# Two decoder layers: layers written out, layer normalisation split between VectorE and ScalarE, last products ordered by columns

**Trace summary.** The page is one execution under the profiler, slowest core; times in us unless marked ns, Lnnn a source line. Parts: engine busy times, 40 slices in busy tenths (PEclk is TensorE's granted clock), DMA queues, the critical chain, the costliest instruction groups (busy, mean ns, idle before and its releaser), DMA issues.

```text
span 1950.7 us, 41638 instructions
## 1 busy us (share of the span) xinstructions
PE 1912.2 (98%) x14552; PEld 1713.1 (88%) x14552; DVE 1421.8 (73%) x2405; ACT 910.3 (47%) x1416; POOL 363.8 (19%) x266
## 2 busy tenths in 40 slices
PE   8989999999999999999999899999999999999998
PEld 7779999999998888888787799999999988888886
DVE  7978997577778888544588789975777788884445
ACT  6445454444444444444364454544444444444443
POOL 0000000000004444444300000000000044444443
PEclk9999999999999999999999999999999999999999
DMA  6244556554545455655452445565454545547553
GB/s 228 90 150 154 181 175 202 164 169 154 169 158 166 162 161 172 236 184 192 142 173 91 161 143 183 173 204 168 155 169 155 171 154 170 163 161 245 185 191 109
DMA packets 90502, 328.44 MB, mean 168 GB/s; under 512 B 10049, under 2 KB 10561, under 8 KB 90177
## 3 DMA queue, kind: packets, MB, share of 16 engines
q1 hardware_dynamic: 87264, 316.71, 50.0%
q10 hardware_dynamic: 3168, 10.89, 1.6%
HBM read 324.41 MB, written 3.15 MB: 168 GB/s over the span
## 4 chain that ended last, share of the span: by engine, by line
PE 91%; DVE 4%; issue 3%; ACT 1%; DMA 1%; DVEq 0%; POOL 0%; SPq 0%; ACTq 0%; POOLq 0%
PE bank L1140 15%; PE bank L1141 14%; PE bank L1142 14%; PE bank L1155 13%; PE bank L1157 13%; PE bank L1156 13%; PE bank L1377 5%; DVE conv_acc L734 1%; PE bank L1222 1%; PE bank L1347 1%; DVE lo L665 0%; DVE residual L699 0%; DVE small L689 0%; DMA raw<-in_stream 0%; PE bank L1266 0%
## 5 line engine op out<-in xcount | busy, mean ns | idle before, releaser
L665 DVE TENSOR_TENSOR lo<-raw,hi 128x1024 fp32r<-128x1024 f32 x600 | 766.1, 1279 | 262.5 <-ACT hi L402 260.7
L402 ACT ACTIVATE hi<-raw 128x1024 fp32r<-128x1024 f32 x600 | 634.1, 1059 | 465.9 <-PE bank L1157 439.9
L1140 PE MATMUL bank<-xt,hi 128*128 128x256 f32 x2432 | 696.9, 287 | 5.1 <-DVE xt L671 4.7
L1142 PE MATMUL bank<-xt,lo 128*128 128x256 f32 x2432 | 687.0, 282 | 0.0
L1141 PE MATMUL bank<-xt,hi 128*128 128x256 f32 x2432 | 686.9, 282 | 0.0
L380 POOL TENSOR_TENSOR w_split<-h,w_split 128x256 fp32r<-128x256 f32 x256 | 362.4, 1416 | 1569.4 <-ACT w_split L603 1179.3
L1140 PEld LDWEIGHTS bank<-xt,hi 128*128 128x128 f32 x2432 | 460.9, 190 | 9.7 <-DVE xt L671 4.3
L1141 PEld LDWEIGHTS bank<-xt,hi 128*128 128x128 f32 x2432 | 461.0, 190 | 0.0
L1142 PEld LDWEIGHTS bank<-xt,lo 128*128 128x128 f32 x2432 | 460.6, 189 | 0.0
L1155 PE MATMUL bank<-hi,w_split 128*128 128x512 f32 x1024 | 409.4, 400 | 0.6 <-POOL w_split L380 0.6
L1157 PE MATMUL bank<-hi,w_split 128*128 128x512 f32 x1024 | 404.4, 395 | 0.0
(11 more groups left out here) (165 smaller groups left out, 1070.4 us busy)
## 6 DMA issues: line engine op xcount, KB each, us to landing
raw<-in_stream SPq DMA_DIRECT2D x600, 512.0 KB, 3.7
ln_g<-in_ln_p ACTq DMA_DIRECT2D x4, 512.0 KB, 7.7
ln_b<-in_ln_p ACTq DMA_DIRECT2D x4, 512.0 KB, 9.7
keys_sb<-in_keys_t ACTq DMA_DIRECT2D x2, 1024.0 KB, 5.2
x_kept<-x ACTq DMA_DIRECT2D x4, 512.0 KB, 5.8
x<-x_kept ACTq DMA_DIRECT2D x4, 512.0 KB, 7.4
x<-in_x SPq DMA_DIRECT2D x2, 512.0 KB, 4.9
result<-x SPq DMA_DIRECT2D x4, 256.0 KB, 2.0
```

The costliest lines, as they stand in the source:

```text
L402: nc.scalar.activation(hi[:, j, :], raw[:, j, :], ACT.Copy).then_inc(*hi_done.one)
L665: vec.tensor_tensor(lo[:, j, :], raw[:, j, :], hi[:, j, :].bitcast(f32), ALU.subtract).then_inc(*lo_done[j].one)
L1140: mm(dst, w_hi, xt[:, k, 0, :], start=k == 0, stop=False)
L1142: last = mm(dst, w_lo, xt[:, k, 0, :], start=False, stop=k == KC - 1)
```

**Old kernel.**

| | value |
|---|---|
| median time (3 runs: 1956.33, 1952.89, 1952.9) | 1952.9 us |
| the profiled execution: own time, span | 1952.54 us, 1950.7 us |
| busy TensorE, VectorE, ScalarE, GpSimd | 98%, 73%, 47%, 19% |
| chain that ended last: TensorE, VectorE, issue, ScalarE | 91%, 4%, 3%, 1% |
| granted TensorE clock, span | 0.992 |
| 124 to 142 us (first normalisation): TensorE busy, granted clock | 13.00 us of 18.00, 0.81 |
| 960 to 990 us (between the layers): the same | 22.26 us of 30.00, 0.83 |
| 1095 to 1115 us (third normalisation): the same | 15.00 us of 20.00, 0.83 |
| 1935 to 1951 us (last normalisation): the same | 7.04 us of 16.00, 0.88 |

**Task.**

```python
def layer_norm(x, g, b):
    mu = jnp.mean(x, axis=-1, keepdims=True)
    xc = x - mu
    var = jnp.mean(xc * xc, axis=-1, keepdims=True)
    return xc * lax.rsqrt(var + 1e-5) * g + b

for l in range(DEPTH):
    q, k, v, a, g = split(x @ w_in[l])
    attn = moba_attention(rope(q), rope(k), v)          # 8 heads, causal
    conv = conformer_conv(a, g, ...)                    # GLU, 31 taps, norm, silu
    mixed = concatenate([attn, conv]) @ w_out[l]
    x = layer_norm(ALPHA * x + mixed, ln1_g[l], ln1_b[l])
    ffn = peer_ffn(x, peer_wq[l], peer_keys[l], peer_u[l], peer_v[l])   # 16,384 experts
    x = layer_norm(ALPHA * x + ffn, ln2_g[l], ln2_b[l])
```

**Patch.** The loop over the layers is written out on GpSimd, ScalarE, VectorE and TensorE. The products of the last four tiles for t = 1 go over all four tiles for columns 0 to 511 first, then over all four for columns 512 to 1023, with a new signal between. The normalisation takes the sum of a row with the residual sums themselves (`accum_out`), makes the negated mean in one operation on VectorE, and leaves the variance to ScalarE: squares of 1,024 elements with the mean as bias, summed by the instruction, then the square root with 1/D as scale and epsilon as bias. The batch statistics, their aggregation and the addition of epsilon are gone. The centred and gained values go into `x` in place of `res`. One conversion of a weight tile on ScalarE moves behind the split of the transposed x.

```diff
-DVE_STEPS = 505
+DVE_STEPS = 493
...
+        ln_spare = inside("ln_squares_unused", 86016, [P, D])
...
-        ln_bias = piece(2)
-        ln_stats, ln_mv, ln_std, ln_rstd = piece(24), piece(4), piece(2), piece(2)
+        ln_sum, ln_mean, ln_squares = piece(2 * TT), piece(TT), piece(TT)
+        ln_std, ln_rstd, eps = piece(TT), piece(TT), piece(1)
...
# GpSimd, ScalarE, VectorE and TensorE alike (pool, act, dve, pe)
-            with act.Fori(0, DEPTH) as layer:
+            for layer in range(DEPTH):
...
                 def root(which, t):
 
-                    act.wait_ge(*ln_var(layer, TT * which + t + 1))
-                    nc.scalar.activation(ln_std[:, t:t + 1], ln_mv[:, 2 * t + 1:2 * t + 2],
-                                         ACT.Sqrt).then_inc(*ln_root.one)
+                    act.wait_ge(*ln_meaned(layer, TT * which + t + 1))
+                    nc.scalar.activation(ln_spare[:, :], res[:, t, :], ACT.Square,
+                                         bias=ln_mean[:, t:t + 1],
+                                         accum_out=ln_squares[:, t:t + 1])\
+                      .then_inc(*ln_squared.one)
+                    act.wait_ge(*ln_squared(layer, TT * which + t + 1))
+                    nc.scalar.activation(ln_std[:, t:t + 1], ln_squares[:, t:t + 1], ACT.Sqrt,
+                                         scale=1.0 / D, bias=eps[:, :]).then_inc(*ln_root.one)
...
                 root(0, 0)
-                for n in range(WQ0, WQ0 + HI_LEAD):
-                    head(0, n)
+                head(0, WQ0)
+                head(0, WQ0 + 1)
                 root(0, 1)
                 x_heads(4)
+                head(0, WQ0 + 2)
...
                 def layer_norm(which, gain, shift, last):
 
-                    for t in range(TT):
-                        halves = [slice(c * HALF, (c + 1) * HALF) for c in range(2)]
-                        if t < TT - 1:
-                            dve.wait_ge(*first_summed(layer, which + 1))
-                        else:
-                            dve.wait_ge(*tile_used(layer, (WQ0, TILES)[which]))
-                        summed = [step(vec.scalar_tensor_tensor(
+                    halves = [slice(c * HALF, (c + 1) * HALF) for c in range(2)]
+
+                    def summed(t, c):
+
+                        cols = halves[c]
+                        step(vec.scalar_tensor_tensor(
                             res[:, t, cols], x[:, t, cols], ALPHA, acc_banks[2 * t + c][:, :],
-                            ALU.mult, ALU.add)) for c, cols in enumerate(halves)]
-                        for c, cols in enumerate(halves):
-                            step.settle(summed[c])
-                            step(vec.bn_stats(ln_stats[:, 12 * t + 6 * c:12 * t + 6 * c + 6],
-                                              res[:, t, cols]))
-                        step.settle_alone(dve_held)
-                        step(vec.bn_aggr(ln_mv[:, 2 * t:2 * t + 2],
-                                         ln_stats[:, 12 * t:12 * t + 12]))
+                            ALU.mult, ALU.add,
+                            accum_out=ln_sum[:, 2 * t + c:2 * t + c + 1]))
+
+                    def centred_gain(t):
+
                         step.settle()
-                        var = ln_mv[:, 2 * t + 1:2 * t + 2]
-                        vec.tensor_scalar_add(var, var, EPS).then_inc(*ln_var.one)
-
+                        vec.tensor_scalar(ln_mean[:, t:t + 1], ln_sum[:, 2 * t:2 * t + 1],
+                                          ln_sum[:, 2 * t + 1:2 * t + 2], -1.0 / D,
+                                          ALU.add, ALU.mult).then_inc(*ln_meaned.one)
+                        dve.wait_ge(*ln_meaned(layer, TT * which + t + 1))
                         for cols in halves:
                             step(vec.scalar_tensor_tensor(
-                                res[:, t, cols], res[:, t, cols], ln_mv[:, 2 * t:2 * t + 1],
-                                gain[:, cols], ALU.subtract, ALU.mult))
+                                x[:, t, cols], res[:, t, cols], ln_mean[:, t:t + 1],
+                                gain[:, cols], ALU.add, ALU.mult))
+
+                    def scaled_shift(t):
+
                         dve.wait_ge(*ln_root(layer, TT * which + t + 1))
                         step(vec.reciprocal(ln_rstd[:, t:t + 1], ln_std[:, t:t + 1]))
                         step.settle()
-                        for c, cols in enumerate(halves):
+                        for cols in halves:
                             vec.scalar_tensor_tensor(
-                                x[:, t, cols], res[:, t, cols], ln_rstd[:, t:t + 1],
+                                x[:, t, cols], x[:, t, cols], ln_rstd[:, t:t + 1],
                                 shift[:, cols], ALU.mult, ALU.add).then_inc(*last.one)
+
+                    dve.wait_ge(*first_summed(layer, which + 1))
+                    summed(0, 0)
+                    summed(0, 1)
+                    centred_gain(0)
+                    dve.wait_ge(*half_summed(layer, which + 1))
+                    summed(1, 0)
+                    scaled_shift(0)
+                    dve.wait_ge(*tile_used(layer, (WQ0, TILES)[which]))
+                    summed(1, 1)
+                    centred_gain(1)
+                    scaled_shift(1)
...
                 def last_tiles(wait, stationary):
 
 
-                    for t in range(TT):
+                    halves = [(0, 0, 0), (0, HALF, 1)]
+
+                    def piece_of(t, j, chunks):
+
+                        return tokens_by_tile(
+                            t, j, lambda part, t, k: stationary(part, t, j), chunks,
+                            model_banks[t], False, j == RING - 1)
+
+                    for j in range(RING):
+                        wait(j)
+                        last = piece_of(0, j, halves)
+                    last.then_inc(*first_summed.one)
+                    for c in range(2):
                         for j in range(RING):
-                            if t == 0:
-                                wait(j)
-                            last = tokens_by_tile(
-                                t, j, lambda part, t, k, j=j: stationary(part, t, j),
-                                [(0, 0, 0), (0, HALF, 1)], model_banks[t], False,
-                                j == RING - 1)
-                            if t == TT - 1:
+                            last = piece_of(1, j, halves[c:c + 1])
+                            if c == 1:
                                 last.then_inc(*tile_used.one)
-                        if t == 0:
-                            last.then_inc(*first_summed.one)
+                            elif j == RING - 1:
+                                last.then_inc(*half_summed.one)
```

More of the change, by code:

```diff
@@ L281, in build @@
         first_summed = signal("first_tokens_summed", 2)
+        half_summed = signal("second_tokens_half_summed", 2)
         params_in = signal("params_in", 3, 16)
@@ L290, in build @@
         sc_ps = signal("scores_ps", HEADS)
-        masks_made = signal("masks_made", 2)
+        masks_made, eps_made = signal("masks_made", 2), signal("eps_made", 1)
         max_done, exp_done = signal("max_done", HEADS), signal("exp_done", 2 * HEADS)
@@ L301, in build @@
         silu_done = signal("silu_done", CT)
-        ln_var, ln_root = signal("ln_var", 2 * TT), signal("ln_root", 2 * TT)
+        ln_meaned, ln_squared = signal("ln_mean", 2 * TT), signal("ln_squares", 2 * TT)
+        ln_root = signal("ln_root", 2 * TT)
         x1_ready = signal("x1_ready", 2 * TT)
@@ L375, in _ @@
               .then_inc(*consts_made.one)
-            with pool.Fori(0, DEPTH) as layer:
+            for layer in range(DEPTH):
                 def w_rest(i, j):
@@ L413, in root @@
                 def root(which, t):
-                    act.wait_ge(*ln_var(layer, TT * which + t + 1))
-                    nc.scalar.activation(ln_std[:, t:t + 1], ln_mv[:, 2 * t + 1:2 * t + 2],
-                                         ACT.Sqrt).then_inc(*ln_root.one)
+                    act.wait_ge(*ln_meaned(layer, TT * which + t + 1))
[6 more added lines that the diff above has]
+                                         scale=1.0 / D, bias=eps[:, :]).then_inc(*ln_root.one)
+                if layer == 0:
+                    act.wait_ge(*eps_made(0, 1))
                 head(0, AG0)
@@ L651, in _ @@
                 dve.sem_inc(w_done.sem, 1)
+            vec.memset(eps[:, :], EPS).then_inc(*eps_made.one)
             vec.tensor_copy(ident_b[:, :], ident[:, :]).then_inc(*masks_made.one)
@@ L657, in _ @@
                 dve.sem_inc(*x_ready.one)
-            with dve.Fori(0, DEPTH) as layer:
+            for layer in range(DEPTH):
                 step = Steps(dve, dve_steps, layer * DVE_STEPS, DVE_STEPS)
@@ L1116, in _ @@
             pe.wait_ge(*consts_made(0, 1))
-            with pe.Fori(0, DEPTH) as layer:
+            for layer in range(DEPTH):
                 def transpose_x(ready, before):
```

**Forecast.** TensorE was taken to bound the kernel almost everywhere, VectorE's chain the four normalisations. 1952.9 - 6.8 (normalisations) - 1.7 (return to layer 2) = 1944.4 us, leaned to 1944.0 for the clock; range 1940.0 to 1947.0.

**Outcome.** Change in run time: -0.45%.

The changed kernel took 1946.3 us (median of 14 runs, 1943.54 to 1951.39) beside 1956.11 us for the kernel before (14 runs on the same chips, 1951.77 to 1958.31). The ratio is 0.9955, 95% interval [0.9945, 0.9965]: 0.45% faster, which is 8.8 us of 1956.11 (the two medians lie 9.8 us apart). The profiled execution took 1944.52 us with a span of 1942.6 us, 8.1 us less than before.

What follows compares the result with a forecast made beforehand.

Steps and rivals of the forecast that it cites:

- VectorE's chain bounds these places, and TensorE the rest: Whole kernel: TensorE bounds almost everywhere, 98% of the span busy; VectorE's chain alone sets the time at the four layer normalisations.
- Products keep their number and cost: TensorE's products throughout the kernel: same number and same cost, so no term for them in the sum.
- A shorter gap might also spare part of the low clock: Shorter TensorE waits might spare part of the low clock (0.81 granted over 124 to 142 us); lean from 1944.4 to 1944.0.
- So 1.7 saved, four times: 6.8 us: Four normalisations: chain, 6.2 us at the program's end, falls to 4.5 us, saving 1.7 us each, 6.8 us in all.
- The new chain: Normalisation at program end: 0.65 sum, 0.4 mean, 1.9 squares and root, 0.2 reciprocal, 1.42 shift, given as 4.5 us.
- ScalarE's, put at 1.9 us from the mean to the root: Within each normalisation's new chain: squares, square root and their waits on ScalarE, 1.9 us.
- The mean and its waits: Within each normalisation's new chain: one tiny mean on VectorE with its waits, 0.4 us.
- the sum that moved off the chain: Each normalisation: first 512 columns summed while TensorE works on the second 512; one sum of two (1.28 us together) leaves.
- I count 1.7 us there: Return to the second layer: written out, ScalarE's table load and tile conversion start during the normalisation, saving 1.7 us.
- The starting value: Time of the kernel before, from which the savings were subtracted: 1952.9 us.
- The way to no gain: Written-out second layer: three or four code waits like 2.67 us, ending at 1953 or above; within 0.2%: 0.06, slower: 0.03.

**Why the prediction was right or wrong.**

**The measured cause.** The kernel is 0.45% faster (ratio 0.9955; medians 1946.3 and 1956.11 us) because the chain between TensorE's last product of a normalisation and its next work became shorter: 2.03 us at each of four normalisations, and 2.4 us more at the return to the second layer, 10.5 us in all. With the normalisation and the order of products changed but the loop over the layers kept, the ratio was 0.9969, and the first, third and last normalisation had the same 2 us; with the loop alone written out, the passage between the layers took 12.80 us in place of 15.25 and the other normalisations were as before. Then 2.5 of the 10.5 us came back in the profiled execution: behind the first normalisation 1.05 us by products at half clock and 0.5 us by two waits for a weight tile, in the second layer 0.9 us net by half clock. With TensorE kept busy by unneeded products in the same gaps, the clock stayed up behind these normalisations and the ratio was 0.992.

**That VectorE's chain bounds these places, and TensorE the rest: right.** All of the gain lies in the four normalisations (10.5 us), and TensorE was busy for 1912.2 us in both traces.

**"Products keep their number and cost": the number right, the cost wrong. This is the step of the sum that failed.** The 14,552 products are the same, but behind the first normalisation 26 of them ran at half clock before the clock rose (0.41 us or more each), where 15 had in the kernel before. The stretch at half clock stood at 134.67 to 141.50 us before and at 134.96 to 141.79 after, while the next work began 2.08 us earlier, so the head start was run at half speed: at the 31st product only 1.03 us of it were left (142.15 in place of 143.18 us). By the end of the first layer 1.6 of the 2.03 us were gone, with two waits of 0.24 us for the low part of a weight tile. The prediction had the clock only as a bonus ("A shorter gap might also spare part of the low clock", 0.4 us). That came true at the return to layer 2, where the stretch shrank from 10.24 to 3.41 us and gave 0.67 us, and not at the first normalisation. The unneeded products show the cause: with TensorE kept busy in the gaps, the stages behind the first three normalisations took 2.49, 1.07 and 1.44 us less than in the changed kernel, at the same length of the normalisations. The Trainium skill's "TensorE: Matmul & The Clock Gate" (section "HAM oscillation — how this bites in real kernels") states that a wait between bursts of products can throttle the engine, so that the next burst starts at half clock. The traces agree: in the changed kernel's first normalisation TensorE stood idle for 2.75 us, made eight transposes, stood idle for 1.17 us, and the products behind that ran at 1.2 GHz.

**"So 1.7 saved, four times: 6.8 us": the mechanism right, the term too small.** Measured were 2.03, 2.03 and 2.01 us, four times 8.1. The new chain was put at 4.5 us (its terms add up to 4.57) and took 4.2 (1935.97 to 1940.16). The mis-sized part is ScalarE's, put at 1.9 us from the mean to the root; the squares (1.15 us), the reading of the accumulator (0.19) and the root (0.29) ran from 1936.94 to 1938.51, 1.6 us, of which 1.4 hide behind the gain. The mean and its waits took 0.24 us in place of 0.4. The share of each edit is known too: with the products back in their old order the normalisations were 0.61 to 0.67 us longer, so 0.6 us is the sum that moved off the chain, as forecast, and 1.4 the statistics; in those, 0.3 us are that VectorE is no longer at the first token half when the last product ends.

**"I count 1.7 us there" for the return to the second layer: the term too small.** It was 2.43 us beyond the normalisation (4.46 - 2.03), and 2.45 with the loop alone written out. Before, ScalarE had 2.67 us of issue and VectorE 1.98 us at the return, and ScalarE loaded a table ahead of its first copy, though it had loaded one for the square root before; with the layers written out and nothing else changed the copy began 0.1 us after the root began, 0.2 us in the changed kernel, and neither the issue nor the load was there. The Trainium skill states in "Runtime: NRT & Kernel Launch" (section "Instruction fetch mechanics") that a taken branch to code outside the fetched window stalls until that code has been fetched. The traces agree: between 973 and 979 us the queues of instructions brought five packets of 8 KB in the kernel before and four with the loop kept, one in the changed kernel and none with the layers alone written out. Which packet each engine waited for they don't show.

**The sum.** 8.5 us were forecast, and a 0.4 us lean; 8.8 us by the ratio were measured. That the two agree is luck, two errors that cancel: 10.5 us gross in place of 8.5, less what was given back, 2.5 us in the profiled execution and 1.7 by the ratio, which no term had. The starting value was off too: 1952.9 us was the median of three runs, that of 14 is 1956.11 us. The measured median of 1946.3 us lies within the range of 1940.0 to 1947.0, but 1956.11 us times the ratio is 1947.3 us, just outside. With the clock held up by unneeded products the same code took 1940.2 us.

**The way to no gain, that written-out engines wait for new code at several places: did not occur.** With the layers written out, the stages outside the return took what they took before (826.78 and 826.71 us beside 826.77 and 826.86).

**Still open.** Why the changed kernel waits twice for the low part of a weight tile behind the first normalisation: the kernel with the unneeded products has the same two waits, the one with the loop kept has not. And 1.6 of the 2.5 us given back are the stretch at half clock in the mixer of layer 2, behind a wait of TensorE of 1.9 us that the kernel before has as well. The stretch was 3.41 us in the trace before, 6.83 in the changed kernel's and absent with the loop kept, so that part can be the chance of one execution and not the change.

**What to carry to other kernels.**

Before shortening a chain that TensorE waits for, look at the granted clock behind the wait: a head start that falls into a stretch at half clock is worth about half (here 1.03 of 2.08 us), and a few small products into a free accumulator bank during the wait gave 6 us here, next to the 8.8 us of the whole change. Taking row sums along with an operation that passes over the data anyway and giving the variance to an idle engine took 1.4 us off each such passage here, and ordering the last products by columns, so that one of two sums runs early, 0.6 us. The return of this loop, with its large body, cost 2.67 us on ScalarE and 1.98 us on VectorE; whether it is worth writing out depends on whether that engine is the last to be ready.

**What the runs showed of the hardware that was not expected.**

- The times spread with the granted clock. Of the changed kernel's 14 runs the one at 1943.54 us had a mean granted clock of 0.994 and the one at 1951.39 us one of 0.990 (0.004 of 1945 us is 7.8 us, the whole difference); of the six runs with unneeded products the fastest (1937.86) had 0.999, the slowest (1944.1) 0.996. Away from the end of the program, the stretches at half clock lasted 3.41, 6.83 or 10.24 us in all six traces, and the mixer of the second layer had one of each of these lengths or none, behind the same wait of 1.9 us. Differences of 2 us are therefore read from stages between two events and not from one total.
- A sum taken with `accum_out` costs VectorE a second instruction, but only 0.08 us (the DVE_READ_ACCUMULATOR row), beside 0.68 us for batch statistics over the same 512 columns in the kernel before. The Trainium skill has that pair in "VectorE: DVE Perf Modes" (section "Two Vector instructions with no wait between them"), and every sum in the traces shows it. On ScalarE the reading takes 0.19 us.
